# Hybrid encoder layer: fourteen unread matmuls ahead of the first input groups are taken out

**Profiler page.** The page is one execution under the profiler, slowest core; times in us unless marked ns, Lnnn a source line. Parts: engine busy times, 40 slices in busy tenths (PEclk is TensorE's granted clock), DMA queues, the critical chain, the costliest instruction groups (busy, mean ns, idle before and its releaser), DMA issues.

```text
span 740.3 us, 13380 instructions; the slowest of 8 cores (736.1 to 740.3 us)
## 1 busy us (share of the span) xinstructions
PE 702.9 (95%) x4424; PEld 439.0 (59%) x4424; DVE 494.2 (67%) x879; ACT 261.6 (35%) x473; POOL 198.1 (27%) x240
## 2 busy tenths in 40 slices
PE   4799999999999999999899999999999999999793
PEld 2355555555666666666566666666656666666452
DVE  3676686878844559647763798657754869455765
ACT  3536626431335541000543552000544540004573
POOL 4537452752006410001033300001022000012673
PEclk9999999999999999999999999999999999999897
DMA  8995100015519754869943499679963786846015
GB/s 167 215 178 196 64 1 1 2 22 97 115 20 165 145 103 78 154 128 150 170 79 58 73 175 213 116 130 156 167 118 60 139 164 114 140 73 93 1 52 178
DMA packets 23475, 82.77 MB, mean 112 GB/s; under 512 B 2192, under 2 KB 13968, under 8 KB 17008
## 3 DMA queue, kind: packets, MB, share of 16 engines
q0 software_dynamic: 12128, 66.34, 51.9%
q1 hardware_dynamic: 11280, 15.57, 6.6%
HBM read 137.95 MB, written 8.59 MB: 198 GB/s over the span
## 4 chain that ended last, share of the span: by engine, by line
PE 84%; DVE 5%; DMA 4%; ACT 3%; issue 2%; POOL 1%; DVEq 0%; SPq 0%; ACTq 0%; POOLq 0%
PE ps L388 28%; PE ps L428 27%; PE ps L344 14%; PE ps L369 8%; PE ps L446 5%; DMA arena<-w_in 3%; PE ps L378 2%; DVE arena L761 1%; PE ps L436 1%; DVE arena L566 1%; ACT arena L1175 1%; DVE arena L696 1%; DMA arena<-xt 1%; DVE arena L771 1%; ACT L1182 1%
## 5 line engine op out<-in xcount | busy, mean ns | idle before, releaser
L388 PE MATMUL ps<-arena 128*128 128x344 bf16 (+1 forms) x1536 | 232.1, 310 | 0.0
L428 PE MATMUL ps<-arena 128*128 128x344 bf16 (+1 forms) x1344 | 198.5, 310 | 0.1
L388 PEld LDWEIGHTS ps<-arena 128*128 128x128 bf16 x1536 | 150.1, 98 | 77.6 <-issue 2.1
L1235 ACT ACTIVATE arena<-arena 128x344 bf16<-128x344 f32 (+1 forms) x192 | 91.4, 489 | 265.0 <-DVE arena L696 264.5
L428 PEld LDWEIGHTS ps<-arena 128*128 128x128 bf16 x1344 | 131.2, 98 | 66.9 <-issue 1.3
L696 DVE TENSOR_SCALAR arena<-ps 128x344 f32<-128x344 f32 (+1 forms) x192 | 97.3, 516 | 65.4 <-ACT arena L1235 38.4
L344 PE MATMUL ps<-arena 128*128 128x416 bf16 (+1 forms) x640 | 123.7, 344 | 5.4 <-DMA arena<-w_in 5.4
L344 PEld LDWEIGHTS ps<-arena 128*128 128x128 bf16 x640 | 62.9, 99 | 59.6 <-issue 11.1
L754 DVE TENSOR_TENSOR arena<-arena,ps 128x344 f32<-128x344 f32 (+1 forms) x84 | 43.2, 514 | 61.5 <-PE ps L428 61.4
L1175 ACT ACTIVATE arena<-arena 128x1376 f32<-128x1376 f32 (+2 forms) x42 | 57.5, 1395 | 73.5 <-DVE arena L754 64.7
L446 PE MATMUL ps<-arena 128*128 128x344 bf16 (+1 forms) x384 | 68.5, 316 | 5.6 <-DVE arena L761 5.2
(11 more groups left out here) (78 smaller groups left out, 511.6 us busy)
## 6 DMA issues: line engine op xcount, KB each, us to landing
arena<-w_up POOLq DMA_DIRECT2D x24, 1024.0 KB, 9.7
arena<-w_down POOLq DMA_DIRECT2D x24, 1024.0 KB, 9.4
arena<-w_gate POOLq DMA_DIRECT2D x12, 512.0 KB, 12.7
arena<-xt SPq DMA_DIRECT2D x6, 832.0 KB, 7.7
yt<-arena SPq DMA_DIRECT2D x12, 344.0 KB, 3.2
arena<-w_in POOLq DMA_DIRECT2D x8, 512.0 KB, 20.5
yt<-arena SPq DMA_DIRECT2D x8, 352.0 KB, 12.7
arena<-w_out POOLq DMA_DIRECT2D x2, 1024.0 KB, 39.0
```

The source lines that it names most:

```text
L388: mm = h.matmul(ps[:, 0:MS[m]], lhsT=w[:, k, c % 4 * 128:c % 4 * 128 + 128], rhs=hm(m)[:, k, :], start=(k == 0), stop=(k == 7))
L428: mm = h.matmul(ps[:, 0:n], lhsT=w[:, k, :], rhs=f[:, k, :], start=(first and k == 0), stop=(k == 15), skip_group_check=not first)
L1235: h.activation(out=FB_(p, c % 2, half)[:, c // 2, :], in_=TMP[u % 6][:, 0:n], func=AF.Square).then_inc(f_done, 1)
```

**Starting point.**

| | before |
|---|---|
| median of 3 runs | 741.35 us (740.74 to 743.15) |
| profiled execution, its own time | 741.91 us |
| span of its slowest core | 740.3 us (cores 736.1 to 740.3) |
| TensorE busy | 702.9 us, 95% |
| VectorE, ScalarE, GpSimd busy | 67%, 35%, 27% |
| chain that ended last | TensorE 84%, VectorE 5%, DMA 4%, ScalarE 3% |
| share of `w_in` transfers in the chain | 3% |

**Reference program.**

```python
def _layer(x, p, ...):
    h = _rms(x, g_mix)
    z = h @ w_in                        # 1024 -> 2048, split as [B | C | v | u]
    a = B * causal_dwconv3(C * v)
    b = scale * blockdiag(trailing_mean_w(u) - u)      # windows 2, 4, 8, 16
    x = x + concat([a, b]) @ w_out
    f = relu(_rms(x, g_mlp) @ w_up)
    x = x + (f * f) @ w_down
    x = x + (p @ w_ple) * sigmoid(_rms(x, g_ple) @ w_ple_gate)
# then a final RMSNorm
```

**Patch.** The helper `warm` and its two calls go. The first call issued six matmuls of 128x416 once the first part of x had been multiplied by its gain, the second eight more once the third part had. Everything else stays in its order.

```diff
-        def warm(k, times):
-            pe.wait_ge(xg[0], k + 1)
-            for _ in range(times):
-                h.matmul(PS[ACCB + 1][:, 0:TS[0]], lhsT=HZ[0][:, k, 0:128], rhs=HZ[0][:, k, 0:TS[0]], start=True, stop=True)
-
 
         ps = bank(("n", 0, 0), [(ln, 1)])
         kept.add(BANK["n", 0, 0])
         quarter(ps, 0)
-        warm(0, 6)
         quarter(ps, 1)
-        warm(2, 8)
         z(0, 0)
         quarter(ps, 2)
         quarter(ps, 3)
```

**Estimate beforehand.** TensorE, busy 95% of the span, was taken to set the time, fed by transfers in the first 34 us. A scale 2.5 us late, less 1 us lost in VectorE's waits, gave 741.35 + 1.5 = 742.8 us, range 740.4 to 745.0.

**After the run.** The edit hardly moved the run time (+0.3%).

The changed kernel took 743.80 us (median of 9 runs, 743.39 to 745.31). The kernel before, run beside it, took 742.23 us as the median of 9 runs, but two of these fell into a slow state in which cores are granted a lower clock (790 and 808 us); without them its median is 741.53 us, and all ratios here are formed without such runs. The ratio is 1.003, 95% interval 1.0019 to 1.0041: about 741.5 x 0.003 = 2.2 us slower (1.4 to 3.0). The profiled execution has a span of 742.0 us on its slowest core (739.7 to 742.0 over the cores).

The account below looks back on a forecast made before the run.

Parts of the forecast that it names:

- Taking the matmuls out saves nothing directly: Before the first weights on TensorE: removing 2.29 and 1.57 us of matmuls saves nothing, since the first group waits for weights.
- The first group at the slow rate, +1.5 us: First projection group on TensorE: without the bursts its 8 matmuls run at the slow rate, 8 x 0.19 = +1.5 us.
- The second half of the sum of squares at the slow rate, +1 us: Second half of the sum of squares on TensorE (1.61 us): takes about 1 us more without the bursts.
- Of these 2.5 us, 1 us is lost in waits that VectorE has anyway: VectorE's chain behind the late scale: its present waits take up 1 us; 1.5 us reaches the norm sum as idle TensorE.
- TensorE absorbs its own slow matmuls at the next wait for weights: Group at 34.38 us on TensorE: its 2.73 us wait for weights takes up the later end of the groups before.
- The opposite case: TensorE behind 34.38 us: shorter gap, clock not falling to 0.50, eleven slow matmuls save up to 1.9 us, giving 739.4 us.
- the doubt in the prediction: Norm sum at 42.09 us: doubted that GpSimd's last norm add comes early enough for the saving of up to 1.9 us.

**Why the prediction was right.**

It said 742.8 us with a range of 740.4 to 745.0, most likely within 0.3% and if not, slower. The kernel took 743.80 us against 741.53 us before (742.23 if two disturbed executions are counted in), a rise of 2.2 us (1.4 to 3.0), where 1.5 us had been forecast. The ratio of 1.003 lies on the border between "within 0.3%" (chance 0.63) and "slower" (0.30).

The main cause: without the fourteen matmuls TensorE runs its first projection group and half of the first sum of squares at a lower rate. The normalization scale, and with it the groups that stand behind the sum in TensorE's queue, come 1.87 us later (mean of eight cores). The work that hangs on it, handed back and forth between VectorE and GpSimd, takes 22.04 to 22.07 us on every core of the changed kernel up to the sum of squares of the next tile's norm (the norm sum below), and TensorE arrives there first and waits. Idle in front of that sum is 1.5 to 1.7 us on seven of eight cores of the changed kernel, and 0 on six of eight before (0.95 and 1.56 on the other two). Over the cores the sum starts 1.75 us later on average; on the slowest core of each kernel it starts at 43.77 instead of 42.09 us.

Point by point:

- **Taking the matmuls out saves nothing directly.** Right. TensorE waited for the first weights in front of the first group either way: 1.40 us of idle before, 3.85 after, with the group at 16.96 and 16.64 us. On two other cores of the kernel before the group follows the eight with under 0.1 us of idle, so there they may have held it up by a little; the mean start over the cores is 15.5 us in both kernels.
- **The first group at the slow rate, +1.5 us.** Right: 3.04 instead of 1.62 us, +1.42. From its start to the next instruction's it is 2.84 us for eight matmuls of 432 columns, 355 ns each, against 1.46 us, 182 ns each: 1.2 and 2.4 columns per ns, the levels of 1.2 and 2.4 GHz. The Trainium skill, "TensorE: Matmul & The Clock Gate", section "Part 1: The HAM clock gate", says that "the default state is throttled, and activity releases the throttle". By that rule the traces agree: with only the last eight matmuls put back, the first group took 1.62 us on all eight cores. The agreement is in the matmuls' durations alone, for the recorded granted clock is 1.00 throughout this stretch.
- **The second half of the sum of squares at the slow rate, +1 us.** Too much. It took 2.22 instead of 1.61 us on the slowest core (1.75 to 2.57 over the cores), since the rate rose while it ran. The delay of the scale was 1.87 us on average, not 2.5.
- **Of these 2.5 us, 1 us is lost in waits that VectorE has anyway.** Wrong in substance. At most 0.45 us were absorbed. VectorE's idle stretches between the first eviction and 36 us were waits of that same chain, for TensorE results that shift along and for GpSimd pieces that VectorE itself feeds: six of them, 3.0 us together before and 3.1 after on the slowest core, so they took up nothing. The real slack is the difference between the chain's 22.06 us and the 22.06 to 22.51 us that the kernel before shows from the end of the sum of squares to the norm sum. The two errors partly cancel, and that is luck: 2.5 - 1.0 = 1.5 forecast, against 1.87 - 0.15 = 1.7 as the mean over the cores. Read from the start of the group that waits for the fifth weights, the distance to the norm sum grew from 7.38 to 9.28 us, 1.9 us, which is 0.26% against the measured 0.30%.
- **TensorE absorbs its own slow matmuls at the next wait for weights.** Right. The group that waits for the fifth weights chunk started at 34.35 us after 2.43 us of idle, against 34.38 after 2.73; on all eight cores of the changed kernel it waits 1.78 to 2.98 us.
- **The opposite case: the granted clock no longer falls behind that wait, and 1.9 us come back from eleven slow matmuls.** That price is a little high: in the kernel before, the 32 matmuls took 7.58 us with the fall and 5.89 without it, 1.7 us, or about nine matmuls at the low rate. The first half happened on three cores of the changed kernel (0, 4 and 7), where 16 matmuls behind the wait took 3.08 us and the granted clock was 1.00. It gave nothing back: these cores waited 1.68 to 1.70 us for GpSimd at the norm sum, as the doubt in the prediction had it, and 1.3 to 2.3 us in front of the group before it. The kernel before shows the same on core 5, where the clock did not fall either and 1.56 us of the 1.7 went into a wait for GpSimd:

```profile
33.73 5.89 PE L344 MATMUL ps<-arena 128*128 128x432 bf16 x32 [2.74 <-DMA arena<-w_in]
41.17 0.94 PE L378 MATMUL ps<-arena 128*128 128x416 f32 x2 [1.56 <-POOL arena L582]
```

  Core 0 of the changed kernel, the two groups and the norm sum:

```profile
32.45 3.08 PE L344 MATMUL ps<-arena 128*128 128x432 bf16 x16 [2.41 <-DMA arena<-w_in]
36.80 2.97 PE L344 MATMUL ps<-arena 128*128 128x416 bf16 x16 [1.27 <-ACT arena L1150]
41.45 0.94 PE L378 MATMUL ps<-arena 128*128 128x416 f32 x2 [1.68 <-POOL arena L575]
```

and its granted clock there (stretch, length, TensorE busy, granted clock, DMA share, GB/s), 1.00 where that of the kernel before had fallen to 0.50 on its slowest core:

```profile
33.00:34.00 1.00, 1.00 (x7) 1.00 1.01 164
34.00:35.00 1.00, 1.00 (x8) 1.00 1.05 168
```

That the late scale costs by itself was shown by a kernel that kept all fourteen matmuls and the full rate, and only issued one projection group ahead of the second half of the sum: ratio 1.0015 (1.0006 to 1.0024), with the same 1.7 us wait for GpSimd on three cores. Its scale was 1.46 us late while the groups from the third on kept their time, and 0.84 us of it arrived at the norm sum (mean of eight cores; 0.7 without two cores whose slow stretch at 34 us was longer). With the order turned the other way, the whole sum of squares ahead of the first group and the fourteen matmuls left out, the loss was gone, ratio 0.9999 (0.9988 to 1.001). In that kernel the first group was at or near full rate as well, so whether slow first matmuls with an early scale would cost anything was not measured. In the changed kernel the slow matmuls delay nothing on TensorE's own path past the fifth weights, for which every core still waits 1.78 to 2.98 us; whether the groups behind them, late without a late scale, would hold up VectorE is open. A second test was less clear: with the scale of the changed kernel made one group later still, the distance grew by another 1.27 us, but the time did not measurably (ratio 1.0033, 1.002 to 1.0046).

Open is the small rest between 1.7 to 1.9 us, read from one execution of each, and 2.2 us of the timed runs; the interval (1.4 to 3.0) holds all of them.

**What to carry to other kernels.**

Matmuls that nobody reads can pay (here 0.3% of the time) in front of a wait for data, where the engine would idle, if they bring it to full rate before work on which a long chain hangs; here eight just ahead of the first weights did it, six somewhat earlier did not on seven cores of eight, and ordering the real work (the sum of squares) into one block ahead of the weights nearly did it without any. Before counting another engine's idle time as slack, ask what ends each wait: a wait for a result that shifts with the delay absorbs none of it. The slack of a chain is read by its length on several cores, as the smallest distance between its first and its last step that any of them shows.

**What the runs showed of the hardware.**

- The granted clock stood at 1.00 in the first 34 us of the kernel before, though its first six bf16 matmuls of 416 columns took 382 ns each and the next eight 196. In this stretch the rate has to be read from the matmuls, not from the granted clock.
- A pause of nearly one length may keep or lose the full rate. With the last eight put back alone, they ran in 1.61 us on core 6, and behind 2.73 us of idle the first group still took 1.62 us. With the first six alone, two fp32 matmuls ran in 0.92 us on core 2, and behind 2.26 us of idle the first group took 2.79 us. Behind about 2.4 us of idle, at 32 to 34 us, the changed kernel shows both as well: 7.71 us for 32 matmuls after 2.43 us on core 2, and 3.08 us for 16 after 2.41 us on core 0.
- Where the full rate survived the wait for the fifth weights, nothing was gained: the 32 matmuls took 5.89 instead of 7.58 us on core 5 of the kernel before, and 1.56 us of it went into the wait for GpSimd.
